# Forty expert groups taken into the context tiles' router, in a two-layer diffusion backbone with product-key experts

## The chip, the cores and the metric

One core of one Trainium2 chip runs one program. The metric is the device time of one execution in microseconds (us); the time before is the median of three runs, and lower is better.

## The reference, cut to what matters

Two layers work on 512 latent tokens and, in layer 0 only for its full length, 256 context tokens, each of 1024 features in float32. In each layer a mixer part (norm, one projection, differential attention, a bidirectional mLSTM, a short convolution, a gated merge) is followed by the expert part:

```python
def peer(h, wq, keys, u_tab, v_tab):
    q = (x @ wq).reshape(N, PEER_HEADS, 2, PEER_DKEY // 2)
    s = jnp.einsum('nhpd,hpkd->nhpk', q, keys)
    top_s, top_i = lax.top_k(s, K)                      # K = 16 of 128 keys, for each of two halves
    cand = top_s[:, :, 0, :, None] + top_s[:, :, 1, None, :]
    best_s, best = lax.top_k(cand.reshape(N, PEER_HEADS, K * K), K)
    ...
    gate = jax.nn.softmax(best_s, axis=-1)
    a = gelu(einsum('tkd,td->tk', u_tab[eb], xb))       # 8 heads x 16 experts for each token
    y = einsum('tk,tkd->td', gb * a, v_tab[eb])
```

The first part, up to `gate`, is the router. The second reads, for each token, 128 expert rows of `u` and of `v`, chosen by the router.

## The kernel before

**Tiles.** Tokens are cut into six tiles of 128: tiles 0 and 1 are the context, 2 to 5 the latents. Stages work on pairs of tiles: pair 0 is the context, pairs 1 and 2 are the latents. The experts work on one tile at a time, a *unit*: units 0 and 1 are the context tiles in layer 0, units 2 to 5 the latent tiles in layer 0, 6 to 9 the same in layer 1.

**A group.** A unit has 128 expert slots, taken two at a time: 64 *groups* in a unit, eight for each router head. A group is, on GpSimd, two gathers (L1131), each of which fetches one row of 2048 floats (`u` and `v` side by side) for each of the 128 tokens, 1 MB in all, into one of the eight slots of `RING`; on VectorE two dot products over 1024 (L2055); on ScalarE, one group later, the gelu, the gate and the two diagonal matrices (L1471, L1474, L1477); on TensorE, two groups later, the sum over `v` with these diagonals into PSUM banks 0 and 1 (L796). GpSimd runs only gathers. It waits for the router's indices of the head (`routed`, written at L2028) and for a free slot (`slots_free`, from TensorE), so it is at most four groups ahead.

**The order.** `schedule()` cuts the program into segments, each a list of stages with a list of groups. `quotas()` deals a segment's groups over the steps of its stages in proportion to the estimated costs in `steps()`. `walk()` then goes through the steps, and each of SyncE, ScalarE, VectorE and TensorE issues, in this one order written out at build time, one step of the stage and then the groups dealt to it. So a VectorE that waits in a group for a gather doesn't go on with the stage. After each stage TensorE, ScalarE and VectorE meet at a barrier (DVE L1497, ACT L1145, PE L399). A group that belongs to a tile that is being routed can't be dealt ahead of its own head: in a `route` stage `routed_upto` caps the quota, at step n, to the groups of the first (n + 1) // 4 - 1 heads, in `quotas`:

```python
                if st[0] == "route" and n < 4 * PH - 1:
                    want = max(done, min(want, routed_upto(items, st[1], st[2], max(0, (n + 1) // 4 - 1))))
```

**A route stage** has eight heads of four steps. For each head TensorE computes the queries (L436) and the scores (L758), ScalarE copies them (L1413, L1420) and takes the softmax (L1425), and VectorE finds the top 16 of two halves and of their 256 sums and works out the indices (L1955 to L2028). There are five such stages: context in layer 0, both latent pairs in layer 0, both latent pairs in layer 1. The fourth of them, pair 1 in layer 1, already holds 41 groups of its own first tile.

**The segments that matter here.** Segment a is the context in layer 0, from `norm1` to `route`, with no groups. Segment b is the latents in layer 0: `norm1`, `qkv`, `da` (attention, 16 units of head and tile, and two closing steps), `mlp`, `ml` (mLSTM, eight units), `mc`, `mln` for both pairs, then `merge` and `route` for pair 1. It holds all 128 groups of units 0 and 1 and four empty places (`BUBBLES`).

Of the kernel before, what the change touches and what calls it, by code (L numbers as in the profile page):

```python
# [82 lines left out]
def steps(kind, l, pairs):  # L83
# [20 lines left out]
    if kind == "route":  # L104
        return [(7.0 if (l, pairs) in FIRST_ROUTES else 5.0)] * (4 * PH)
    return [8.0]


FIRST_ROUTES = ((1, (1,)),)
UNITS = [(0, t) for t in range(NT)] + [(1, t) for t in range(CT, NT)]  # L110


def sequence(us):
    return [(u, g) for u in us for g in range(GROUPS)] + [None] * BUBBLES


def schedule():

    both = (1, 2)
    a = [(k, 0, (0,)) for k in ("norm1", "qkv", "da", "mlp", "ml", "mc", "mln", "merge", "route")]  # L120
    b = [(k, 0, both) for k in ("norm1", "qkv", "da", "mlp", "ml", "mc", "mln")] + [("merge", 0, (1,)), ("route", 0, (1,))]
    c1 = [("merge", 0, (2,)), ("route", 0, (2,))] + [(k, 1, (0,)) for k in ("norm1", "kv", "mlp", "ml")]
    c2 = [(k, 1, (1,)) for k in ("norm1", "qkv", "mlp", "mc")]
    d = [("norm1", 1, (2,)), ("kv", 1, (2,)), ("mlp", 1, (2,)), ("edge", 1, (2,)), ("da", 1, (1,)), ("ml_back", 1, both), ("mln", 1, (1,)), ("merge", 1, (1,))]
    e1 = [("route", 1, (1,)), ("q", 1, (2,)), ("da", 1, (2,)), ("ml_on", 1, both), ("mc", 1, (2,)), ("mln", 1, (2,)), ("merge", 1, (2,)), ("route", 1, (2,))]
    p0 = sequence([0, 1])
    p1 = sequence([2, 3, 4, 5])
    p2 = sequence([6, 7, 8, 9])
    cut = 2 * GROUPS
    return [(a, [], 0), (b, p0, 0), (c1, p1[:cut], 0), (c2, p1[cut:], 8), (d, [], 0), (e1, p2[:cut], 0),  # L130
            ([("final", 2, ())], p2[cut:cut + GROUPS], 8), ([("final", 3, ())], p2[cut + GROUPS:cut + GROUPS + 16], 8),
            ([("final", 4, ())], p2[cut + GROUPS + 16:], 16), ([("final", 5, ())], [], 0)]


SEGMENTS = schedule()
PSEQ = [item for _, items, _ in SEGMENTS for item in items]

# [1994 lines left out]
```

How the kernel before makes its waits and increments, by code:

```python
        @block.tensor  # L383
# [14 lines left out]
            def barrier():  # L398
                pe.drain().then_inc(s("phase_end"), 1)
                pe.wait_ge(s("phase_end"), 3 * nxt("phase_end"))
                clear.update(ROT)
# [1 line left out]
            def fill(key, n=1):  # L403
                if state["rot"] % n:
                    state["rot"] += n - state["rot"] % n
                bs = [2 + (state["rot"] + i) % 6 for i in range(n)]
                state["rot"] += n
                state["filled"] += 1
                for b in bs:
                    if b not in clear:
                        pe.wait_ge(bank_out[b], fills[b])
                    clear.discard(b)
                UNIT[key] = (bs, state["filled"], [fills[b] for b in bs])
                for b in bs:
                    fills[b] += 1
                return bs
# [4 lines left out]
            def weights(l, name, i):  # L422
                n = state["w"]
                assert CHUNKS[n] == (l, name, i), (CHUNKS[n], l, name, i)
                pe.wait_ge(w_in[n % WSLOTS], 16 * (n // WSLOTS + 1))
                state["w"] += 1
                return W_AT + (n % WSLOTS) * WSLOT
# [7 lines left out]
                for i, (a, b) in enumerate(pairs_):  # L435
                    ins = mm(out, a, b, start=(i == 0), stop=(i == last))
                return ins
            pe.wait_ge(s("const_ready"), 1)
            pe.wait_ge(s("csilu"), 1)
            for q in range(AQ):
# [372 lines left out]
            def barrier():  # L815
                sp.wait_ge(s("phase_end"), 3 * nxt("phase_end"))
```

## Time and profile before

| | |
|---|---|
| median of 3 runs | 5707.03 us |
| lowest, highest | 5704.67, 5711.7 us |
| span of the profiled execution | 5713.0 us |
| TensorE, VectorE, ScalarE, GpSimd busy | 4133.3 (72%), 2896.5 (51%), 1716.0 (30%), 1446.2 (25%) us |
| moved by DMA | 1712.66 MB, mean 300 GB/s |

The profiled execution has no time beside its span: the page gives 5713.0 us from the first to the last instruction, 6.0 us above the median of the runs. Busy times are sums over the whole span, and the stages have different limits, so they say little about one stage. DVE is VectorE, ACT ScalarE, PE TensorE, POOL GpSimd and SP SyncE.

### The profile page before, as it was taken

Reading aid. Unit: us, or ns where it says so; the run is one execution under the profiler, and the core shown is the slowest. Engines: PE = TensorE matmul, PEld = TensorE weight load, DVE = VectorE, ACT = ScalarE, POOL = GpSimd, SP = SyncE. Lnnn points to the kernel's source line nnn. Section 1 sums busy time; section 2 is a strip of 40 time slices with the busy share of each in tenths; the row PEclk is TensorE's granted clock in tenths of the full one; section 3 lists DMA queues with packets and bytes.
Section 4 is the critical chain, followed back from the end, with each engine's and each line's share of the span. In section 5 each row is a group of like instructions: output and inputs, shape, how many; then the busy total and the mean of one; then the engine's idle time right before and its main releaser. Section 6 shows DMA issues by size and latency. Waiting matters only on the chain.

```text
span 5713.0 us, 63933 instructions
## 1 busy us (share of the span) xinstructions
PE 4133.3 (72%) x22248; PEld 2503.9 (44%) x22248; DVE 2896.5 (51%) x6835; ACT 1716.0 (30%) x4747; POOL 1446.2 (25%) x1295
## 2 busy tenths in 40 slices
PE   3889668889896687658566677778566797645555
PEld 1678545566573354324222234667324564311111
DVE  1321757635447745874455443321685445954454
ACT  0200126333343343333322222200234253322222
POOL 0000012212222233333344341000231222345443
PEclk7879879979998898879788788759778898877777
DMA  6425448747798799999999995114896799899998
GB/s 256 160 107 173 158 167 295 269 170 295 288 370 326 287 409 395 390 364 383 371 416 411 396 421 221 48 41 162 316 370 236 282 401 372 307 359 421 403 421 353
DMA packets 259316, 1712.66 MB, mean 300 GB/s; under 512 B 37712, under 2 KB 39344, under 8 KB 71600
## 3 DMA queue, kind: packets, MB, share of 16 engines
q0 software_dynamic: 184320, 1342.26, 59.0%
q1 hardware_dynamic: 74672, 366.31, 17.4%
q8 instruction: 176, 2.88, 0.2%
q14 instruction: 148, 1.21, 0.1%
HBM read 1690.43 MB, written 17.92 MB: 299 GB/s over the span
## 4 chain that ended last, share of the span: by engine, by line
PE 41%; DMA 22%; DVE 17%; ACT 6%; issue 4%; DVEq 4%; POOL 3%; ACTq 2%; PEld 1%; SPq 1%; PEldq 0%; POOLq 0%
PE psum L436 25%; DMA arena<-in_uv,arena 18%; PE psum L796 9%; DVE arena L2055 6%; POOL arena L1131 3%; DMA arena<-in_w_ada 1%; DVE arena L1965 1%; DVE arena L1958 1%; PEld psum L436 1%; PE psum L396 1%; DVE arena L1959 1%; PE psum L617 1%; PE psum L618 1%; ACT arena L1226 1%; DMA arena<-in_w_mix 1%
## 5 line engine op out<-in xcount | busy, mean ns | idle before, releaser
L1131 POOL DMA_INDIRECT arena<-in_uv,arena x1280 | 1442.3, 1127 | 4231.1 <-PE psum L796 2795.7
L796 PE MATMUL psum<-arena 64*64 64x512 f32 x10240 | 1559.2, 738 | 934.0 <-ACTq L1478 854.4
L2055 DVE CUSTOM_DVE_ANT_0 arena<-arena 128x1024 f32<-128x1024 f32 x1280 | 1547.2, 1226 | 1121.4 <-DMA arena<-in_uv,arena 1055.0
L436 PE MATMUL psum<-arena 128*128 128x256 f32 (+2 forms) x8480 | 1958.0, 389 | 111.1 <-DVEq L1497 80.9
L436 PEld LDWEIGHTS psum<-arena 128*128 128x128 f32 (+1 forms) x8480 | 1618.6, 195 | 563.6 <-issue 192.0
L796 PEld LDWEIGHTS psum<-arena 64*64 64x64 f32 x10240 | 388.1, 156 | 1864.1 <-ACTq L1478 1176.1
L1471 ACT ACTIVATE arena<-arena 128x2 f32<-128x2 f32 x640 | 130.8, 204 | 1620.4 <-DVEq L2057 1605.0
L1477 ACT ACTIVATE arena<-arena 128x64 f32<-128x64 f32 x1280 | 375.9, 340 | 46.1 <-issue 2.1
L396 PE MATMUL psum<-arena 128*128 128x128 f32 (+1 forms) x680 | 128.1, 343 | 298.4 <-DVE arena L1556 102.5
L1474 ACT ACTIVATE arena<-arena 128x1 f32<-128x1 f32 x1280 | 307.9, 287 | 45.1 <-issue 0.7
L1917 DVE TENSOR_TENSOR arena<-arena,psum 128x256 f32<-128x256 f32 x120 | 50.6, 421 | 460.3 <-ACT arena L1381 458.6
L396 PEld LDWEIGHTS psum<-arena 128*128 128x128 f32 (+1 forms) x680 | 96.6, 177 | 353.2 <-issue 154.3
L1471 ACT ACT_TABLE_LOAD x158 | 202.7, 1283 | 31.9 <-DVEq L2057 28.2
L1381 ACT ACTIVATE arena<-psum 128x256 f32<-128x256 f32 x120 | 46.0, 384 | 394.8 <-PE psum L436 394.6
L2055 DVE DVE_READ_ACCUMULATOR2_ANT arena<- 128x1 f32 x1280 | 105.8, 83 | 0.0
L1381 ACT ACT_TABLE_LOAD x69 | 88.5, 1283 | 51.5 <-PE psum L436 42.5
L1955 DVE MAX8 arena<-arena 128x8 f32<-128x128 f32 (+1 forms) x240 | 69.6, 332 | 67.8 <-ACT arena L1420 55.4
L1612 DVE TENSOR_REDUCE arena<-psum 128x2 f32<-128x1536 f32 (+1 forms) x40 | 61.8, 1545 | 73.9 <-PE psum L522 73.4
L1205 ACT ACTIVATE arena<-psum 128x256 f32<-128x256 f32 x68 | 26.1, 384 | 226.0 <-PE psum L436 225.9
L537 PE MATMUL psum<-arena 128*128 128x128 f32 x416 | 66.2, 314 | 35.9 <-ACT arena L1235 35.9
L1170 ACT ACTIVATE arena<-arena 128x1024 f32<-128x1024 f32 x22 | 23.2, 1057 | 213.1 <-DMA arena<-in_ctx 90.3
L758 PEld LDWEIGHTS psum<-arena 128*128 128x128 f32 x320 | 47.7, 210 | 87.3 <-issue 48.1
(210 smaller groups left out, 2765.2 us busy)
## 6 DMA issues: line engine op xcount, KB each, us to landing
arena<-in_w_in SPq DMA_DIRECT2D x92, 1024.0 KB, 6.1
arena<-in_w_mix SPq DMA_DIRECT2D x120, 768.0 KB, 6.5
arena<-in_w_ada SPq DMA_DIRECT2D x32, 1536.0 KB, 16.3
arena<-in_w_wq SPq DMA_DIRECT2D x40, 1152.0 KB, 8.6
arena<-in_w_wo SPq DMA_DIRECT2D x20, 1024.0 KB, 8.1
arena<-in_uv,arena POOLq DMA_INDIRECT x1280, 10.7
arena<-ada_rows SPq DMA_DIRECT2D x15, 512.0 KB, 5.8
arena<-x_rows SPq DMA_DIRECT2D x14, 512.0 KB, 6.0
```

Source lines behind the costliest of these rows:

```text
L396: return mm(out, in_, IDENT[0:n, 0:n], start=True, stop=True, is_transpose=True)
L436: ins = mm(out, a, b, start=(i == 0), stop=(i == last))
L537: ins = mm(psum[:, 3840:3840 + P], wt[:, kt * P:(kt + 1) * P], V[:, kt, h * P:(h + 1) * P], start=(kt == 0), stop=(kt == nk - 1))
L796: ins = mm(psum[o, r_ * 512:r_ * 512 + 512], DIAG[rows, c, :], RING[rows, sl, D + half * 512:D + (half + 1) * 512], start=first, stop=last ...
L1131: pool.indirect_dma_start(RING[:, sl, :], None, io["uv"], bass.IndirectOffsetOnAxis(IDX[:, t, h * TOPK + k:h * TOPK + k + 1], 0)).then_inc ...
L1381: A.activation(sig[:, n % 4, :], bank(b, PW), ACT.Sigmoid).then_inc(s("sig"), 1)
L1471: A.activation(GELU[:, c0:c0 + GS], ACTS[:, c0:c0 + GS], ACT.Gelu)
L1474: A.activation(WGT[:, c:c + 1], GELU[:, c:c + 1], ACT.Copy, scale=GATE[:, t, h * TOPK + k:h * TOPK + k + 1])
L1477: A.activation(DIAG[:, c, :], PAIR, ACT.Copy, scale=WGT[:, c:c + 1])
L1612: V_.reduce_max(MX, psum[:, 1024:3072].rearrange("p (m n) -> p m n", m=2)[:, :, 0:nk], AX.X)
L1955: V_.max(v[:, 0:8], sc)
L2055: V_.tensor_tensor_reduce(out=RING[:, sl, 0:D], in0=RING[:, sl, 0:D], in1=XT[:, u % 2, :], scale=1.0, scalar=0.0, op0=ALU.mult, op1=ALU.ad ...
```

## The change

The context's route stage becomes a segment of its own, which takes the first 40 groups (unit 0, heads 0 to 4). Segment b keeps the other 92 places. `FIRST_ROUTES` gives this stage's steps an estimated cost of 7.0 in place of 5.0; as it is now the only stage of its segment, a common factor changes no quota in it.

```diff
-FIRST_ROUTES = ((1, (1,)),)
+FIRST_ROUTES = ((0, (0,)), (1, (1,)))
...
-    a = [(k, 0, (0,)) for k in ("norm1", "qkv", "da", "mlp", "ml", "mc", "mln", "merge", "route")]
+    a = [(k, 0, (0,)) for k in ("norm1", "qkv", "da", "mlp", "ml", "mc", "mln", "merge")]
+    first = [("route", 0, (0,))]
...
+    early = 40
-    return [(a, [], 0), (b, p0, 0), (c1, p1[:cut], 0), (c2, p1[cut:], 8), (d, [], 0), (e1, p2[:cut], 0),
+    return [(a, [], 0), (first, p0[:early], 0), (b, p0[early:], 0), (c1, p1[:cut], 0), (c2, p1[cut:], 8), (d, [], 0), (e1, p2[:cut], 0),
```

The arithmetic of `quotas()` gives this dealing, in groups (in segment b the last four of `route` are the empty places):

| stage of layer 0 | steps | before | after |
|---|---|---|---|
| route, context | 32 | 0 | 40 |
| norm1, both latent pairs | 4 | 3 | 2 |
| qkv | 16 | 14 | 10 |
| da | 18 | 17 | 12 |
| mlp | 23 | 15 | 10 |
| ml | 8 | 13 | 9 |
| mc | 16 | 17 | 12 |
| mln | 2 | 2 | 1 |
| merge, pair 1 | 30 | 26 | 18 |
| route, pair 1 | 32 | 25 | 18 |

Step by step, in the new segment and in the route stage of layer 1 that holds 41 groups before and after:

```
context, layer 0, after:   0000 0008 0007 1004 1121 1211 1121 1211
pair 1, layer 1:           0000 0008 0007 1005 1112 1121 1211 1211
```

All later segments have the same quotas as before.

## Rows read from the trace of the kernel before

**Rows 1.** The page: span, busy time by engine, DMA bytes and rate

```profile
span 5713.0 us, 63933 instructions
PE 4133.3 (72%) x22248; PEld 2503.9 (44%) x22248; DVE 2896.5 (51%) x6835; ACT 1716.0 (30%) x4747; POOL 1446.2 (25%) x1295
```

**Rows 2.** Windows: the route stages: start:end, us, busy by engine, clock, DMA, GB/s

```profile
598.80:747.70 148.90, 77.97 (x320) 64.73 (x320) 123.50 (x512) 18.64 (x65) 7.84 (x8) 0.75 0.32 119
4002.40:4296.50 294.10, 170.93 (x944) 85.13 (x944) 222.50 (x676) 89.22 (x280) 90.88 (x86) 0.79 0.88 346
1740.20:1943.50 203.30, 126.73 (x688) 71.02 (x688) 176.19 (x598) 62.15 (x187) 47.18 (x48) 0.83 0.79 302
4801.80:5023.10 221.30, 148.13 (x784) 76.83 (x784) 192.46 (x628) 75.00 (x225) 66.57 (x60) 0.82 0.86 328
```

**Rows 3.** Waits of VectorE in the route of layer 1, pair 1: total, times, longest

```profile
DVE arena L2055 <- DMA arena<-in_uv,arena: 41.6, 23, 6.1
DVE arena L1955 <- ACT arena L1420: 13.3, 1, 13.3
```

**Rows 4.** Windows of L2055 alone (VectorE's dot products), in four route stages

```profile
598.80:747.70 148.90, 0.00 (x0) 0.75 0.32 119
1740.20:1943.50 203.30, 50.03 (x84) 0.83 0.79 302
4002.40:4296.50 294.10, 98.78 (x164) 0.79 0.88 346
4801.80:5023.10 221.30, 69.02 (x116) 0.82 0.86 328
```

**Rows 5.** Timeline of VectorE inside the first burst of that route: start, us

```profile
4065.27 1.24 DVE L2055 CUSTOM_DVE_ANT_0 arena<-arena 128x1024 f32<-128x1024 f32 x1 [1.23 <-DMA arena<-in_uv,arena]
...
4075.21 1.23 DVE L2055 CUSTOM_DVE_ANT_0 arena<-arena 128x1024 f32<-128x1024 f32 x1 [1.25 <-DMA arena<-in_uv,arena]
```

**Rows 6.** Windows: stages of the latents in segment b, all engines

```profile
782.00:897.70 115.70, 115.62 (x640) 82.17 (x640) 51.58 (x104) 30.24 (x102) 28.69 (x28) 1.00 0.84 306
1039.20:1176.40 137.20, 127.60 (x688) 85.86 (x688) 75.61 (x174) 45.76 (x121) 35.42 (x30) 0.96 0.74 276
1331.60:1481.80 150.20, 148.54 (x784) 106.16 (x784) 64.36 (x138) 37.59 (x109) 35.69 (x33) 0.98 0.82 300
1481.80:1512.40 30.60, 10.26 (x48) 4.73 (x48) 17.76 (x22) 10.50 (x20) 3.66 (x5) 0.61 0.50 163
1512.40:1740.20 227.80, 210.73 (x1136) 147.20 (x1136) 91.78 (x167) 100.60 (x205) 58.09 (x53) 0.97 0.94 360
```

**Rows 7.** Windows of L796 alone (a group's matmuls): qkv, mlp, mc

```profile
782.00:897.70 115.70, 27.26 (x224) 7.19 (x224) 1.00 0.84 306
1039.20:1176.40 137.20, 30.77 (x240) 7.99 (x240) 0.96 0.74 276
1331.60:1481.80 150.20, 32.87 (x272) 8.83 (x272) 0.98 0.82 300
```

**Rows 8.** Windows of stages without groups: mln (context), merge (layer 1, pair 1)

```profile
407.60:422.00 14.40, 7.31 (x72) 3.16 (x72) 8.71 (x11) 2.69 (x4) 0.00 (x0) 0.77 0.62 237
3827.20:4002.40 175.20, 159.28 (x720) 137.77 (x720) 30.12 (x63) 16.47 (x36) 0.00 (x0) 0.95 0.49 167
```

**Rows 9.** L1612, one per attention unit: a group in each; then none in layer 1

```profile
L1612 DVE TENSOR_REDUCE arena<-psum x14: 1757/1758/1758, 916.9 to 1006.0; 128x2 f32<-128x1536 f32 x14
...
L1612 DVE TENSOR_REDUCE arena<-psum x6: 1757/1758/1758, 3642.7 to 3671.0; 128x2 f32<-128x1536 f32 x6
```

**Rows 10.** L1796, one per mLSTM unit: with groups (segment b), then without (layer 1)

```profile
L1796 DVE TENSOR_TENSOR arena<-arena x6: 166/166/167, 1202.3 to 1296.9; 128x4 f32<-128x4 f32 x6
...
L1796 DVE TENSOR_TENSOR arena<-arena x5: 166/167/167, 3717.8 to 3797.8; 128x4 f32<-128x4 f32 x5
```

**Rows 11.** Windows of these two mLSTM stages

```profile
3691.80:3812.80 121.00, 97.44 (x388) 85.64 (x388) 34.90 (x110) 11.20 (x27) 0.00 (x0) 0.50 0.00 0
1176.40:1331.60 155.20, 133.23 (x712) 97.41 (x712) 77.68 (x196) 47.00 (x111) 28.19 (x26) 0.69 0.44 168
```

**Rows 12.** Waits of VectorE over the whole of segment b

```profile
DVE arena L2055 <- DMA arena<-in_uv,arena: 91.2, 34, 8.6
```

## The prediction

> **What bounds the kernel now.** I read four views in this order. The page first: TensorE is the busiest engine, but at 72% of a span of stages with different limits [rows 1], so nothing follows from it for one stage. Then the windows, cut at the barriers. In the context's route stage, which holds no groups, VectorE is busy 123.50 of 148.90 us and the DMA engines 0.32 of the time [rows 2]: VectorE's top-16 work sets the pace, gathers would find free bandwidth, and TensorE is half idle. In the stages of segment b that hold the groups now, `qkv`, `mlp`, `mc` and `merge`, TensorE is busy 115.62 of 115.70, 127.60 of 137.20, 148.54 of 150.20 and 210.73 of 227.80 us [rows 6]: there a group costs what its matmuls cost. Then the windows of the two lines that carry a group, L2055 and L796, and last the waits. So the change takes groups away from TensorE's full stages and gives them to VectorE's full stage. The question is what a group costs in either place.
>
> **What the 40 groups cost in the context's route.** The trace holds nearly this stage already. The route of layer 1, pair 1, has the same eight heads and 41 groups of its own first tile, dealt by the same cap: bursts of 8, 7 and 5 groups at the ends of heads 1, 2 and 3, then one or two a step. After the change the context's route has 8, 7, 4 and the same 20 behind. Layer 1's takes 294.1 us, the context's now 148.9 [rows 2]: 41 groups cost 145.2 us, 3.54 each.
>
> That sum comes apart. VectorE's busy time rises by 222.50 - 123.50 = 99.0 us, and its dot products are 98.78 us for 164 records, two instructions for each of 82 slots, so 2.41 us a group [rows 2, 4]. The other 46.2 us are idle VectorE, of which 41.6 us are waits of the dot products for a gather [rows 3]. They come from the bursts: GpSimd can be four groups ahead, so the fifth and later ones of a burst arrive at the pace of the transfers. Between 4065.27 and 4075.21 us four dot products pass, so 2.48 us for each gather and 4.97 us for each group, twice VectorE's work [rows 5]. VectorE is stuck there with the router's heads behind it in its own order; ScalarE's next score copies wait for VectorE, TensorE's next scores for ScalarE.
>
> One group less than in that row falls out of a burst, at 4.97 us. So the context's route goes to 294.1 - 5.0 = 289.1 us, and **the cost is 289.1 - 148.9 = 140.2 us**. All that the groups issue is in the row: SyncE's load of the tile (`XT`), of the gate row and of the residual (eight DMAs at group 16), GpSimd's gathers, ScalarE's table loads. Nothing of this is new in kind, only earlier. Bounds: the last route of layer 1 has 29 groups with no burst, as its groups belong to a tile routed before, and takes 221.3 us: (221.3 - 148.9) / 29 = 2.50 us a group [rows 2]. With that the cost would be 100 us. From above I take 150 us, the whole 145.2 and 5 more for the router weights and the second layer's modulation columns, which SyncE fetches at the start of this stage only. I take 140, because cap and bursts are the same as in the row of 41.
>
> **What segment b gives back.** Forty fewer, by stage:
>
> - `qkv`, 4 fewer. TensorE is full at a granted clock of 1.00 [rows 6], a group's matmuls take 27.26 / 14 = 1.95 us [rows 7]: 7.8 us.
> - `mc`, 5 fewer at 32.87 / 17 = 1.93: 9.7 us. `mlp`, 5 fewer at 30.77 / 15 = 2.05: 10.3 us [rows 7].
> - `merge`, 8 fewer. With 26 groups it takes 227.8 us [rows 6], in layer 1 without any 175.2 [rows 8]: 2.02 a group, 16.2 us.
> - `da`, 5 fewer. A unit with a group takes (1006.0 - 916.9) / 13 = 6.85 us, one without (3671.0 - 3642.7) / 5 = 5.66 [rows 9]: 1.19 a group, 6.0 us.
> - `route`, 7 fewer. It holds 21 real groups within the window (84 records at four a group, rows 4) and costs 203.3 - 148.9 = 54.4 us more than the empty one [rows 2]: 2.59 each, 18.1 us.
> - `norm1` and `mln`, one fewer each, at (30.6 - 2 x 14.4) / 2 = 0.9 [rows 6, 8]: 1.8 us.
> - `ml`, 4 fewer: nothing. With groups a unit takes (1296.9 - 1202.3) / 5 = 18.9 us, in layer 1 without any (3797.8 - 3717.8) / 4 = 20.0 [rows 10]. Two things cancel there. TensorE's granted clock is 0.69 with groups and 0.50, its 1.2 GHz level, without [rows 11], so the groups fill idle gaps and bring part of the stage to 2.4 GHz. The Trainium skill (TensorE: Matmul & The Clock Gate, What's actually happening) says that an idle array runs at the lower level and activity releases it; the trace agrees. By that rule alone the stage should lose time when groups leave it; by TensorE's busy time it should gain some.
>
> The sum is 7.8 + 9.7 + 10.3 + 16.2 + 6.0 + 18.1 + 1.8 = **69.9 us given back**. Bounds: below, `ml` goes all the way to 20.0 us a unit, 8 x 1.1 = 8.8 us lost, `norm1` and `mln` give nothing, and the route's 25 places count instead of 21 (54.4 / 25 = 2.18, 15.2 us in place of 18.1), 56 us in all. Above, every group gives 2.6 us, as in the route: 104 us.
>
> Later segments keep their quotas and start with the same four groups fetched ahead, so I count no change for them. The edit of `FIRST_ROUTES` costs nothing: it is a common factor in a segment of one stage.
>
> **Sum.** 140.2 - 69.9 = +70.3 us. The profiled span of 5713.0 us goes to 5783, and the median of 5707.0, which stands 6.0 us below that span, to 5777.3.
>
> **The rivals.**
>
> *The bursts cost no waiting.* If gathers of the context's tile arrive in time, by emptier queues, a group costs 2.50 us as in the last route, 100 us in all, and the result is +30, about 5737 us. For it: DMA share is 0.32 in the empty stage. Against it: in the burst the pace is 2.48 us a gather with nothing else to fetch, and the stage of 41 groups had its waits at a mean DMA share of 0.88 [rows 2, 5].
>
> *The mLSTM stage loses its clock.* With nine groups in place of 13 the array has longer gaps and could stay at 1.2 GHz: 8.8 us lost, and 56 us given back in all. With 145 to 150 us of cost this is +89 to +94, about 5799 us. For it: the granted clock is 0.50 without groups and 0.69 with them [rows 11]. Against it: every unit still has one group. The skill's rule named above is the same mechanism, and its full effect is the 20.0 us of a unit without groups.
>
> *Faster: segment b is bound by its gathers.* Its DMA share is 0.74 to 0.94 in its four large stages [rows 6]. If each group left there freed a whole gather pair, 4.97 us, 40 would give back 199 us and the kernel would fall by 59 us, to 5648. It decides from 140.2 / 40 = 3.5 us a group on. Against it: over segment b VectorE waits 91.2 us for gathers [rows 12], 0.7 us for each of the 128 groups. Even if all of it vanished with the 40, 28 us would come on top of 69.9 and the sum would still be +42.
>
> *No net change.* It needs the cheap bound of the cost and the dear one of the return together: 100 - 104 = -4 us.
>
> **How the numbers follow.** What a measurement of this kernel can tell from no change is about 0.2%, 11 us. Chances: the forecast, +55 to +85, 0.78; bursts without waiting, around +30, 0.07; lost clock and the high cost, around +92, 0.08; beyond +93 for reasons that I don't see, 0.02; within 11 us, 0.02; faster, 0.03. Slower is 0.78 + 0.07 + 0.08 + 0.02 = 0.95. The range leaves out the faster and the unchanged cases, the lower half of the +30 case and what lies beyond +93: +38 to +93 on the median, 5745 to 5800 us.
>
> **What the changed kernel's profile would show.** The context's route stage takes about 289 us in place of 148.9, with about 160 records on L2055 and some 40 us of waits for gathers on VectorE. The stages from the latents' `norm1` to the route of pair 1, 1195.8 us now, take about 1126. `ml` stays within 9 us of 155.2, its granted clock between 0.50 and 0.69. `merge` falls to about 212 and pair 1's route to about 185 us. Everything after it keeps its length. I am wrong if the context's route stays near 250 us (no waits in the bursts), or if segment b gives back over 100 us, that is if a group's price there isn't TensorE's.

## The result, and the profile after

The median goes from 5709.36 to 5783.82 us (four runs each), a ratio of 1.0122 with a 95% interval of 1.0103 to 1.0141: +59 to +81 us, where 5777 us, or +70, was forecast. (The quotient of the two medians themselves is 1.0130, +74 us, inside the same interval. Where a change of the whole is given in us below, it is the ratio's.) The profiled execution has a span of 5773.7 us, 60.7 above the 5713.0 of the profile before, and 10 us below the median of its own runs.

The windows of the changed kernel, cut at the same barriers; the columns are those of [rows 2], with the busy times in the order TensorE's matmuls, its weight loads, VectorE, ScalarE, GpSimd, each with its number of records as (x...). First the context's route, then pair 1's route in layer 1, which kept its 41 groups, then the latents' stages `qkv`, `da`, `mlp`, `ml`, `mc`, `mln`, `merge` and `route` of segment b:

```profile
598.60:885.80 287.20, 170.63 (x928) 84.94 (x928) 219.56 (x672) 87.73 (x275) 91.34 (x84) 0.77 0.88 345
4066.80:4357.40 290.60, 170.49 (x944) 84.55 (x944) 222.23 (x676) 89.13 (x280) 94.42 (x86) 0.78 0.89 350
923.50:1032.60 109.10, 108.99 (x576) 81.68 (x576) 41.71 (x88) 25.51 (x82) 17.96 (x18) 0.98 0.63 232
1032.60:1169.60 137.00, 94.51 (x624) 55.59 (x624) 98.16 (x172) 89.17 (x168) 27.69 (x24) 0.93 0.51 185
1169.60:1301.00 131.40, 117.48 (x608) 83.32 (x608) 65.99 (x156) 37.09 (x94) 25.63 (x22) 0.95 0.61 221
1301.00:1448.80 147.80, 128.76 (x648) 97.11 (x648) 68.04 (x180) 42.00 (x91) 19.58 (x19) 0.65 0.38 138
1448.80:1587.20 138.40, 137.76 (x704) 103.06 (x704) 49.61 (x116) 28.78 (x82) 26.82 (x24) 0.99 0.67 245
1587.20:1613.00 25.80, 6.49 (x32) 3.83 (x32) 15.38 (x18) 7.94 (x14) 1.88 (x2) 0.60 0.29 104
1613.00:1824.80 211.80, 195.56 (x1008) 144.51 (x1008) 72.81 (x135) 77.95 (x155) 40.07 (x36) 0.96 0.84 307
1824.80:2010.30 185.50, 111.62 (x576) 68.26 (x576) 159.15 (x570) 50.23 (x150) 33.59 (x32) 0.80 0.64 242
```

The context's route has become the twin of layer 1's: 287.2 against 290.6 us, VectorE busy 219.56 against 222.23. Before it took 148.90 [rows 2]. All of segment b, and all that follows it:

```profile
885.80:2010.30 1124.50, 913.19 (x4840) 645.21 (x4840) 578.94 (x1451) 382.72 (x892) 196.96 (x180) 0.87 0.61 225
2010.30:5773.70 3763.40, 2606.87 (x14200) 1428.11 (x14200) 1967.97 (x4393) 1151.94 (x3386) 1174.04 (x1016) 0.82 0.84 334
```

Segment b took 1943.5 - 747.7 = 1195.8 us before [rows 2, 6], so it gives back 71.3. What follows took 3769.5 us before (5713.0 less 1943.5) and takes 3763.4 now, with no instruction moved in it. That this stretch differs by 6 us means little: in the profiles of e1 to e6 below, which leave it alone too, it takes 3768.7 to 3781.6 us. So this profile's +60.7 is 138.3 in the route, -71.3 in segment b, -6.1 behind it and -0.2 ahead. Without the 6 us that belong to no edit the two changed places make +67.

What VectorE's dot products (L2055 before, L2057 here) cost in the context's route, by the windows of that line and by the waits of VectorE (in total, times, longest):

```profile
598.60:885.80 287.20, 96.10 (x160) 0.77 0.88 345
```

```profile
DVE arena L2057 <- DMA arena<-in_uv,arena: 37.1, 18, 5.5
DVE arena L1957 <- ACT arena L1422: 11.1, 1, 11.1
DVE arena L2057 <- issue: 5.5, 32, 0.2
```

96.1 us of dot products, 37.1 of waits for gathers and 5.5 of short pauses that the view puts to `issue` are 138.7 us: that is the whole growth of the stage.

### The profile page after: what moved, and what is told of

It reads as the page before. It is cut to its first block, busy times and chain, and to the rows that moved or that the text cites. A ratio compares the mean times of both kernels' runs of the same rounds, so it can differ in the third digit from the quotient of the medians.

```text
span 5773.7 us, 63923 instructions
## 1 busy us (share of the span) xinstructions
PE 4148.2 (72%) x22248; PEld 2509.8 (43%) x22248; DVE 2895.4 (50%) x6835; ACT 1703.0 (29%) x4736; POOL 1466.2 (25%) x1295
## 4 chain that ended last, share of the span: by engine, by line
PE 41%; DMA 22%; DVE 18%; ACT 5%; issue 4%; DVEq 4%; POOL 3%; ACTq 1%; PEld 1%; SPq 0%; PEldq 0%; another core or an unknown queue 0%; POOLq 0%
PE psum L438 25%; DMA arena<-in_uv,arena 18%; PE psum L798 9%; DVE arena L2057 6%; POOL arena L1133 3%; DMA arena<-in_w_ada 1%; DVE arena L1967 1%; DVE arena L1960 1%; PEld psum L438 1%; PE psum L398 1%; DVE arena L1961 1%; PE psum L619 1%; PE psum L620 1%; ACT arena L1228 1%; PE psum L654 1%
## 5 line engine op out<-in xcount | busy, mean ns | idle before, releaser
L1133 POOL DMA_INDIRECT arena<-in_uv,arena x1280 | 1462.3, 1142 | 4273.6 <-PE psum L798 2834.7
L798 PE MATMUL psum<-arena 64*64 64x512 f32 x10240 | 1578.0, 746 | 1021.1 <-ACTq L1480 916.0
L2057 DVE CUSTOM_DVE_ANT_0 arena<-arena 128x1024 f32<-128x1024 f32 x1280 | 1546.8, 1225 | 1129.4 <-DMA arena<-in_uv,arena 1054.1
L398 PE MATMUL psum<-arena 128*128 128x128 f32 (+1 forms) x680 | 127.6, 343 | 268.3 <-DVE arena L1558 75.7
L2057 DVE DVE_READ_ACCUMULATOR2_ANT arena<- 128x1 f32 x1280 | 105.8, 83 | 0.0
L524 PE MATMUL psum<-arena 64*128 64x256 f32 (+1 forms) x288 | 66.6, 581 | 33.9 <-ACT arena L1228 31.1
## 6 DMA issues: line engine op xcount, KB each, us to landing
arena<-in_w_ada SPq DMA_DIRECT2D x32, 1536.0 KB, 16.2
```

Source lines behind the costliest of these rows:

```text
L398: return mm(out, in_, IDENT[0:n, 0:n], start=True, stop=True, is_transpose=True)
L524: ins = mm(psum[:, 1024 + m * 1024 + a:1024 + m * 1024 + b], qt[rows, h, i * P:(i + 1) * P], KT[rows, h, a:b], start=True, stop=True)
L798: ins = mm(psum[o, r_ * 512:r_ * 512 + 512], DIAG[rows, c, :], RING[rows, sl, D + half * 512:D + (half + 1) * 512], start=first, stop=last ...
L1133: pool.indirect_dma_start(RING[:, sl, :], None, io["uv"], bass.IndirectOffsetOnAxis(IDX[:, t, h * TOPK + k:h * TOPK + k + 1], 0)).then_inc ...
L2057: V_.tensor_tensor_reduce(out=RING[:, sl, 0:D], in0=RING[:, sl, 0:D], in1=XT[:, u % 2, :], scale=1.0, scalar=0.0, op0=ALU.mult, op1=ALU.ad ...
```

## The experiments

Eight of the ten have several executions and a ratio to the kernel before; e2 and e5 have a single execution, so only their stages are read. Changes of a stage are against the profile before unless another is named.

**e1: the same 40 groups without bursts.** In `quotas`, for the context's route alone, no step takes more than two, which gives 0 for seven steps, 2 for twelve, then 1 or 2.

```diff
+                    if st[1:] == (0, (0,)):
+                        want = min(want, done + 2)
```

> The changed kernel, with its 40 groups in the context's route stage capped at two a step: 0 for seven steps, 2 a step for twelve, then 1 or 2, in place of bursts of 8, 7 and 4. Theory (the 37 us of waits for gathers in that stage come from the bursts, GpSimd being only four groups ahead): the stage falls from 287 to about 250 us, between 242 and 260, the rest of the kernel stays, and the whole stands 25 to 42 us above the kernel before in place of some 70. Rival (a group costs 3.5 us in a route stage wherever it stands, through the chain of engines): the stage stays at 280 to 290 us and the whole at +65 to +75.

The ratio to before is 1.0081 (1.0063 to 1.01), so +46 us, 0.41% below the changed kernel. The windows and the waits of VectorE in the stage:

```profile
596.70:864.10 267.40, 169.37 (x928) 84.44 (x928) 219.64 (x672) 87.98 (x275) 92.27 (x84) 0.81 0.94 370
```

```profile
DVE arena L2059 <- DMA arena<-in_uv,arena: 15.4, 16, 2.1
DVE arena L2059 <- issue: 7.4, 34, 1.3
```

Waits fall from 37.1 to 15.4 us and the stage by 19.8, with the same VectorE work. The direction is the theory's; the size is not, as 250 was expected and 267 came, and the whole is at +46 us where +25 to +42 was expected. The longest wait is 2.1 us in place of 5.5, and the DMA share is 0.94: what is left are short waits of a stage whose engines of transfer are full.

**e2: the same bursts, half the bytes.** The 40 groups fetch only the `u` half of each row, from a copy of `u` alone (`u_half`, made beside `uv`); the `v` halves aren't fetched.

```diff
-                        pool.indirect_dma_start(RING[:, sl, :], None, io["uv"], bass.IndirectOffsetOnAxis(IDX[:, t, h * TOPK + k:h * TOPK + k + 1], 0)
+                        dst, src = (RING[:, sl, 0:D], io["u_half"]) if u == 0 and g < 40 else (RING[:, sl, :], io["uv"])
+                        pool.indirect_dma_start(dst, None, src, bass.IndirectOffsetOnAxis(IDX[:, t, h * TOPK + k:h * TOPK + k + 1], 0)
...
```

> The changed kernel, whose first 40 groups fetch only the first half of each row (u, 0.5 MB a gather in place of 1 MB); their v halves are left as they were in the ring, so the output differs. All instructions and waits stay. Theory (bursts wait for bytes): waits of the dot products for gathers in the context's route fall from 37 us to under 10, the stage from 287 to 248 to 256 us. Rival (they wait for GpSimd's issues or for the slots that TensorE frees, not for bytes): waits stay over 25 us and the stage over 275 us.

One execution took 5776.02 us. The gain of the stage doesn't show in it: segment b and what follows, both left alone, came out 7.9 and 13.1 us longer than in the changed kernel's profile. The stage:

```profile
598.00:865.30 267.30, 164.17 (x928) 83.47 (x928) 218.65 (x671) 88.83 (x277) 94.26 (x84) 0.81 0.62 214
```

```profile
DVE arena L2059 <- DMA arena<-in_u_half,arena: 16.7, 12, 4.2
```

Again 267.3 us, and neither side as expected: the waits fall by 20 us, but 16.7 stay at a DMA share of 0.62. They are fewer and longer than in e1 (12, up to 4.2 us). The first burst shows where the longest comes from. From 643.27 us on, VectorE works through the four groups that are ready without a wait; GpSimd gets its first free slot only as the last of them is under way, and VectorE's fifth group comes 4.2 us late:

```profile
652.53 1.53 POOL L1135 DMA_INDIRECT arena<-in_u_half,arena  x1 [16.25 <-PE psum L798]
657.51 1.23 DVE L2059 CUSTOM_DVE_ANT_0 arena<-arena 128x1024 f32<-128x1024 f32 x1 [4.24 <-DMA arena<-in_u_half,arena]
```

A slot comes free only when TensorE has summed its group, which is issued two groups behind VectorE. So this part of the waiting comes with the depth of the ring and not with the bytes.

**e5: both edits together.**

> The changed kernel with both edits of before: 40 groups at two a step at most, and only the u half of each row fetched by them (the v halves are left as they were, so the output differs). Each edit alone left 15 to 17 us of waits for gathers on VectorE in the context's route, at 267 us. Theory (two causes: spread out, the transfers fill the DMA engines; thin but in bursts, the ring's four groups run out and the next gathers wait for slots that TensorE frees): together the waits fall under 5 us and the stage to 249 to 256 us, which is 148.9 plus 40 groups of VectorE's own 2.55 us. Rival (an own-tile route has a further cost that is neither): waits stay over 10 us or the stage over 260.

One execution took 5748.68 us. Windows and the whole list of VectorE's waits at L2061 (the dot products here) in the stage:

```profile
599.30:850.10 250.80, 164.37 (x928) 82.22 (x928) 218.78 (x672) 87.75 (x275) 90.97 (x84) 0.82 0.68 227
```

```profile
DVE arena L2061 <- issue: 7.3, 40, 0.5
```

No wait for a gather is left, and the stage takes 250.8 us: 148.9 plus 40 times 2.55. So the cost of 40 groups in this stage, 138.3 us, is 101.9 us of VectorE's own time and 36.4 us of waiting that has two causes. Either edit alone takes 20 us of it. With full rows the transfers need 4.97 us a group [rows 5], so 39.8 us for the eight groups of a head. A head without waits takes by my estimate 148.9 / 8 + 8 x 2.55 = 39.0 us, and SyncE's loads want the DMA engines too, so full rows leave waits even when spread. In bursts the ring's four groups are used up, and the next gathers start only as TensorE frees slots (the two lines of e2).

**e3: 20 groups in place of 40** (`early = 20`).

> The changed kernel with 20 groups in the context's route in place of 40: one burst of 5, else at most 1 a step. Theory (2.5 us for a group outside bursts, about 1.8 us given back by segment b): the stage takes 148.9 + 50 = 199 us, up to 205; segment b falls by 36 us; the whole is +13 to +20 us against the kernel before. Rival (cost in proportion to the groups, 3.45 us each): the stage takes 218 us and the whole is +33 to +37 us.

The ratio is 1.0032 (1.002 to 1.0045), +18 us, inside the theory's 13 to 20. The stage and segment b:

```profile
596.50:807.10 210.60, 124.24 (x608) 72.41 (x608) 171.14 (x592) 59.60 (x173) 48.81 (x44) 0.77 0.72 271
807.10:1966.90 1159.80, 962.14 (x5160) 656.30 (x5160) 627.76 (x1531) 425.63 (x1006) 239.76 (x220) 0.87 0.68 254
```

```profile
DVE arena L2057 <- DMA arena<-in_uv,arena: 11.1, 4, 5.3
```

Segment b gives back 36.0 us for 20 groups, 1.80 each; for 40 it was 71.3, 1.78 each. The stage costs 61.7 us, 3.1 a group, against 50 expected: the dot products wait 11.1 us in four waits, 5.3 and 2.2 of them for the fifth group of the one burst. By the profile the two places make 61.7 - 36.0 = +25.7 us, above the theory's 20, as the route stands 6 us above its expected upper end. The 18 us of the runs, with an interval of 11 to 26, lie inside the range but can't be told from 25.7, so that the total met the theory is in part luck.

**e4: the mLSTM stage emptied, with the kernel before as base.** Its steps get no cost in `steps()`, so its 13 groups go to the other stages of segment b.

```diff
-        return [10.0] * len(ml_units(kind, l, pairs))
+        return [(0.0 if (l, pairs) == (0, (1, 2)) else 10.0)] * len(ml_units(kind, l, pairs))
```

> The kernel before, with the latents' mLSTM stage in layer 0 emptied of its 13 groups, which go to the other stages of segment b; the context's route holds none. Theory A (a group there costs TensorE's time, 1.9 us, and the granted clock adds little): the stage falls from 155 to about 130 us, the other stages rise by 26, the whole stays within 5 us. Theory B (the groups lift TensorE's clock, and the stage without them runs at the 1.2 GHz level at 20 us a unit): the stage stays at 153 to 162 us at a granted clock of 0.50, and the whole is +20 to +32 us. The changed kernel's stage, with 9 groups, took 147.8 us at 0.65.

The ratio is 1.0073 (1.0056 to 1.009), +42 us. The emptied stage, then its neighbour `qkv` with 16 groups in place of 14:

```profile
1193.80:1349.80 156.00, 126.87 (x504) 111.42 (x504) 46.51 (x144) 13.80 (x33) 0.00 (x0) 0.50 0.03 14
780.90:907.30 126.40, 122.57 (x672) 84.42 (x672) 56.64 (x112) 32.65 (x112) 34.01 (x32) 0.97 0.85 317
```

In the stage theory B stands; the whole is at +42 us (+32 to +51), above its +20 to +32. Thirteen groups in this stage cost nothing that one profile each can show: 155.2 us with them at a granted clock of 0.69 [rows 11], 156.0 without at 0.50. (The last section shows that this stage can differ by 20 us with the same work.) The Trainium skill (TensorE: Matmul & The Clock Gate, What's actually happening) has the lower clock as the default and activity as what releases it. This trace agrees that more matmuls lift the clock, from 0.50 to 0.69. But the stage at 0.50 is no idle one: with the mLSTM's matmuls alone TensorE is busy 126.87 of 156.00 us by its records, and the lower level holds all the same. The surprise is the other side: segment b grew to 1988.0 - 746.9 = 1241.1 us, so the same 13 cost 45 us elsewhere, 3.4 each, where the 40 that left had given 1.8 each.

**e6: the mLSTM stage filled** (22.0 in place of the 0.0 above: 25 groups).

> The kernel before, with 25 groups in the latents' mLSTM stage in place of 13 and 12 fewer in the other stages of segment b. Emptied of groups that stage kept its 156 us while the 13 groups cost 44 us elsewhere. Theory (groups there fill gaps and lift the clock, so they cost nothing yet): the stage stays at 150 to 165 us, the others fall by 25 to 40 us, the whole is -15 to -35 us against the kernel before. Rival (the gaps are full at 13, and each further group costs 2.6 us as in a route): the stage rises to 180 us or more and the whole is within 10 us of before.

The ratio is 1.0041 (1.0026 to 1.0055), +23 us. The stage:

```profile
1164.70:1360.20 195.50, 149.37 (x904) 91.33 (x904) 109.24 (x246) 62.38 (x171) 53.84 (x50) 0.77 0.69 266
```

My theory fell. Twelve groups more cost 40.3 us in these two profiles, 3.4 each (1.7 to 5 with the 20 us by which the stage can differ), so the gaps are full at some number below 25, while the other stages gave 26 for the 12 that left them. The rival had the stage right and the total too low, as it took 2.6 us a group there.

**e7: own groups in pair 1's route, none in the context's.** The kernel before, with this schedule and the cap of two a step for that stage:

```diff
+    second = [("route", 0, (1,))]
-    return [(a, [], 0), (b, p0, 0), (c1, p1[:cut], 0), (c2, p1[cut:], 8), ...
+    return [(a, [], 0), (b, p0, 0), (second, p1[:own], 0), (c1, p1[own:cut1], 0), (c2, p1[cut1:], 8), ...
```

with `own = 40`, `cut1 = cut + 26`, and `b` without its route.

> The kernel before (no groups in the context's route), with the 21 groups of the context that stand in pair 1's route in layer 0 moved into the earlier stages of segment b, 40 groups of that route's own first tile put in their place at two a step, and so 40 fewer in the two segments behind it. Theory (those segments are bound by their gathers, 5.0 us a group, so only there is a group worth more than it costs in a route): pair 1's route rises from 203 to about 267 us, the other stages of segment b by 50 to 85 us in sum, the two segments behind (1547 us together) fall by about 200 us, and the whole is -50 to -90 us against the kernel before. Rival (a group there is worth 2.5 us like elsewhere): they fall by 100 us and the whole is +15 to +50 us.

The ratio is 0.9846 (0.9825 to 0.9868): -88 us, 5629 us. The two segments behind, in this kernel and then before:

```profile
2056.00:3401.00 1345.00, 996.27 (x5616) 524.04 (x5616) 741.10 (x1596) 462.42 (x1390) 477.27 (x428) 0.85 0.97 390
```

```profile
1943.50:3490.60 1547.10, 1092.35 (x6224) 549.33 (x6224) 839.47 (x1756) 511.76 (x1585) 568.59 (x504) 0.85 0.97 392
```

They fall by 202 us for 40 groups, 5.05 each, at a DMA share of 0.97 in both. Here the transfer is the price, as the faster rival of the prediction had claimed of segment b. Pair 1's route rises to 268.9 us, the stages of segment b ahead of it from 992.5 to 1039.9.

**e8, e9, e10: the same in layer 1, and twenty early groups once more.** e8 adds to e7 the same edit for the last route of layer 1. e9 adds to e8 twenty groups in the context's route, at two a step at most. e10 adds to e8 the cap of two a step in pair 1's route of layer 1.

> The kernel of the run before (40 own groups in pair 1's route of layer 0, none in the context's), with the same in layer 1: the groups of its last route stage move forward (54 in place of 41 in pair 1's route, 74 in place of 58 in the stages between), and 40 groups of the last route's own first tile take their place. Theory (the tail behind the last stage is nothing but gathers at 5.0 us a group): the tail of 690 us falls by about 200 us, the last route rises from 221 to about 268, pair 1's route from 292 to about 345, the stages between by about 40 us, and the whole is some 60 us below the run before, -135 to -165 us against the kernel before. Rival (the tail is bound by something that doesn't shrink with its groups): no more than -100 us.

> The kernel of e8_own2, with 20 groups in the context's route at two a step at most, and so 20 fewer in the stages of segment b ahead of pair 1's route. Cost by the measured stages: 20 x 2.55 us of VectorE and up to 6 us of waits, 51 to 57 us. Theory (in segment b a further group now costs 3 us, as 25 more of them cost there, because its stages hold 1.2 times as many): 20 x 3 = 60 us back, the whole within 12 us of e8_own2. Rival (they are worth 1.8 us, as measured when the 40 left the kernel before): 36 us back, the whole 15 to 21 us above e8_own2.

> The kernel of e8_own2, with pair 1's route in layer 1 dealt at two a step at most as well (48 groups two a step and 6 at its end, in place of six bursts of 8). Theory (bursts of 8 leave the ring dry, spread ones only meet the pace of the transfers): that stage falls by 15 to 35 us and the whole by as much against e8_own2. Rival (at 54 groups the stage is bound by 5.0 us a group of transfer either way): less than 8 us.

| kernel | median, us | ratio to before, interval |
|---|---|---|
| e8 | 5619.53 | 0.9832, 0.9815 to 0.9848 |
| e9 | 5617.25 | 0.984, 0.9822 to 0.9859 |
| e10 | 5565.99 | 0.9737, 0.9719 to 0.9756 |

e8 fell short of its -135 us and met its rival's bound, though not for the rival's reason. The tail behind the last route, e8 first and then before, did shrink:

```profile
5159.30:5637.30 478.00, 252.68 (x1440) 60.06 (x1440) 228.03 (x368) 127.53 (x464) 217.30 (x172) 0.74 0.96 392
```

```profile
5023.10:5713.00 689.90, 369.87 (x2080) 87.20 (x2080) 329.00 (x530) 178.72 (x664) 311.96 (x252) 0.75 0.97 395
```

212 us for 40 groups. They were spent in pair 1's route of layer 1, whose 54 groups came in five bursts of 8, one of 7 and one of 6 (376.9 us against 345 expected), in the last route (277), and in the stages between (574 against 509 us in e7). e10 shows the bursts' part. The route of 54 groups, e8 and then e10, each with its waits for gathers:

```profile
3931.40:4308.30 376.90, 200.25 (x1152) 93.25 (x1152) 254.53 (x728) 103.17 (x343) 124.54 (x112) 0.75 0.83 334
```

```profile
DVE arena L2060 <- DMA arena<-in_uv,arena: 92.4, 53, 6.2
```

```profile
3924.30:4251.60 327.30, 209.14 (x1152) 95.23 (x1152) 254.37 (x728) 105.83 (x345) 126.05 (x112) 0.81 0.96 385
```

```profile
DVE arena L2060 <- DMA arena<-in_uv,arena: 35.4, 34, 2.2
```

57 us of waiting go and 50 us of the stage, beyond the 15 to 35 that I had expected; the DMA share goes from 0.83 to 0.96. e10, at 5566 us, is the fastest version: 2.6% below the kernel before and 3.8% below the changed one.

e9 is not to be told from e8, as its theory had it: the two ratios differ by 0.0008, 5 us. With intervals of 10 us to either side of each, the runs alone don't exclude the rival's 15; the stages do. Twenty early groups cost 204.0 - 148.4 = 55.6 us in the context's route. The stages ahead of pair 1's route, e8 and then e9:

```profile
748.40:1808.40 1060.00, 913.72 (x5128) 604.77 (x5128) 553.19 (x1099) 442.68 (x1045) 268.23 (x248) 0.89 0.78 299
```

```profile
800.30:1784.60 984.30, 856.04 (x4841) 578.76 (x4841) 504.48 (x1019) 410.73 (x944) 234.24 (x212) 0.92 0.75 282
```

They give back 75.7 us, of which 17 are the mLSTM stage at another clock (last section). The other 58 us for 19 groups are 3.1 each, and not the rival's 1.8.

## Why the prediction was right or wrong, point by point

**The context's route, +140.2 forecast, +138.3 measured.** The route of 41 groups was the right row to take. Its parts held as well: 96.1 us of dot products against 40 x 2.41 = 96.4, and 37.1 us of waits. The cause that I gave for the waits, bursts against a pace of 4.97 us a group, is half of it: e1 and e2 show that either the bytes or the burst can be removed for 20 us, and only both together (e5) for all. The bound of 2.50 us a group was sound: without any waits it is 2.55. The rival in which the bursts cost no waiting is out: it needed 249 us and 287 came. Its mechanism, gathers on time, appears only in e5.

**Segment b, 69.9 us back forecast, 71.3 measured.** The closeness of the sum is in part luck: 7.4 of the 71.3 us are the `ml` stage, forecast at nothing and of no fixed length, and all the others together gave 63.9. Stage by stage, forecast against measured: `qkv` 7.8 and 6.6, `da` 6.0 and 4.5, `mlp` 10.3 and 5.8, `mc` 9.7 and 11.8, `merge` 16.2 and 16.0, `route` 18.1 and 17.8, `norm1` and `mln` 1.8 and 1.4 (one grew by 3.4, the other fell by 4.8), `ml` 0 and 7.4. The mis-sized terms are `mlp`, by 4.5 us too much, and `ml`, by 7.4 too little, with smaller misses in `mc` (2.1), `da` (1.5) and `qkv` (1.2). For `mlp` I counted TensorE's full time for a group, 10.3 us for five. Its busy time did fall by 127.60 - 117.48 = 10.1 us, but TensorE wasn't full there, and its idle time rose from 9.6 to 13.9 us [rows 6]: 4.3 us of what left became idle time. Where a stage begins and ends may matter too, as a group's matmuls come two groups after its dot products, over a barrier; no run separates that.

**The `ml` step.** The forecast put it at nothing, clock against work. In this one profile the stage is 7.4 us shorter. In three further programs with the same nine groups in it, it takes 144.3, 155.3 and 143.4 us (e1, e2, e5), and e4 without any takes 156.0. The scatter with nine groups is 12 us, wider on the short side than the bounds that I gave it, and none of the four is above the 155.2 us of before by more than 0.1, so the forecast's "nothing" is neither confirmed nor refuted. The rival "lost clock" named a mechanism that is there, as the clock goes with the length (0.68 at 143.4 us, 0.61 at 155.3). Its 8.8 us above 155.2 came in no run with nine groups, and not in e4 either, at a clock of 0.50 throughout:

```profile
L1796 DVE TENSOR_TENSOR arena<-arena x6: 165/166/166, 1219.8 to 1319.8; 128x4 f32<-128x4 f32 x6
```

The units do stand 20.0 us apart there, as the rival had it, but only six of the eight units have this line. From its last record to the end of the stage, where the last two units stand, it is 30.0 us in place of 34.7 [rows 10, 11], as the matmuls of five groups are gone from there. The bound of 8 x 1.1 us took the loss of the six for all eight.

**Faster, with segment b bound by its gathers.** Out: a group there was worth 1.8 us, below the 3.5 at which it decides. e7 shows the same mechanism, at 5.05 us a group, where the DMA share is 0.97. In segment b it was 0.74 to 0.94.

**Later segments unchanged.** 3763.4 us against 3769.5, inside their scatter. The forecast took it that the median stands 6 us below the span of the profile, as before. After the change it stands 10 us above: the span came to 5773.7 where 5783 was forecast, and the median to 5783.8, 6.5 above the forecast. So the whole is met within a scatter of some 10 us, and no closer.

What I had not seen at all is that the price of a group in segment b grows with the groups that stand there already. These are its stages from `norm1` to `merge` without `ml`, from the profile of each kernel:

| kernel | groups in them | us |
|---|---|---|
| changed | 65 | 791.2 |
| e3 | 80 | 810.1 |
| e6 | 84 | 814.6 |
| before | 94 | 837.3 |
| e9 | 94 | 835.4 |
| e4 | 104 | 873.7 |
| e7 | 113 | 893.3 |
| e8 | 113 | 893.7 |

Between 65 and 94 groups one costs 1.6 us, between 94 and 113 it costs 3.0. It doesn't matter whether groups are put in or taken out: e9 takes 19 from the 113 of e8 and comes back to the length before. The forecast, which only took groups away, stayed on the cheap side.

Part of the dearer price can be read in `qkv` of e4, where two more groups cost 10.7 us. Their own matmuls are 2 x 1.95 = 3.9 us. TensorE's idle time grows from 0.08 to 3.83 us, and nearly all of that is one wait for a group's diagonals from ScalarE, whose dot products VectorE had begun late, behind its own work for the stage:

```profile
862.57 3.69 PE L796 MATMUL psum<-arena 64*64 64x512 f32 x16 [3.42 <-ACTq L1478]
```

After this wait the granted clock is 0.50 from 862.5 to 866.3 us and 0.85 in the 7.7 us behind, and the same 16 matmuls take 3.69 us in place of 1.95. That accounts for the remaining 3.1 us. In `qkv` before there is no such wait. Whether the other stages go the same way is open.

## What to carry to other kernels

A piece of filler work has a different price in each stage: here 1.8 us out of a segment whose large stages are full of matmuls, and about 3 once that segment holds more of it; 2.55 in a stage full of VectorE, 3.5 if it comes there in bursts behind a shallow ring; and 5.0 to 5.3 in stretches whose DMA engines are busy 0.96 to 0.97 of the time. Moving it pays only from the dear stage to the cheap one, so first find the stretch with the fullest DMA engines and ask what can stand before it; this change took the work from where it was cheap. A stage elsewhere in the same profile that already holds the planned mix is a good forecast of the new one, down to its waits: here 289 us against 287.

## What the runs showed of the hardware

The latents' mLSTM stage, whose matmuls are short and stand between waits, doesn't have one length. Its windows in e7 and e8, whose programs are dealt alike up to there, with the same 15 groups in the same steps and the same 744 matmul records:

```profile
1212.90:1359.50 146.60, 115.65 (x744) 77.94 (x744) 84.77 (x206) 49.68 (x121) 35.74 (x32) 0.83 0.60 222
1214.60:1380.90 166.30, 139.30 (x744) 98.33 (x744) 84.92 (x206) 49.65 (x121) 34.31 (x32) 0.68 0.51 191
```

VectorE and ScalarE are busy equally long, TensorE 115.65 and 139.30 us, at mean granted clocks of 0.83 and 0.68 between the levels of 1.2 and 2.4 GHz. That is 20 us, 0.35% of the kernel, for the same code in one stage. e10, dealt alike up to there as well, took 166.1 us at 0.68. What decides between the two lengths no run shows. A single profile can't price an edit in such a stage to better than that.
